# Strassen's scheme for the second product of a squared-ReLU MLP

## The edit

The first product of all 32 tiles runs ahead of the second product, half by half (28 tiles of the first half, the convolution's last product, 4 more tiles, then 32 tiles of the second half). Its squared tiles go to SBUF (two ACT instructions, where there had been three and one of DVE) and are stored to DRAM. The second product of groups 0 to 6 takes four blocks A of a weight unit and four blocks B of the hidden tiles (two contraction blocks by two output blocks by two token halves) and makes seven products of sums in place of eight products. A product is a `part`: two contraction tiles by three passes, six matmuls. Four sums of A for each unit are made by DVE and split by ACT and POOL; four sums of B for each of two tile pairs in a group are made by POOL. The operands are reloaded from DRAM and split by ACT and DVE into 24 slots, one group ahead. Running sums are kept in a PSUM bank, and six of the seven parts are followed by a DVE addition into the residual (product 2 gathers over all seven groups in banks of its own and is added once). Group 7 is worked as before, from reloaded tiles. The waits and addresses that follow from this, and the merging of some semaphores, are left out here.

```diff
-NH = 2 * GT
+LAST = HG - 1
+FILL = 4
+NHR = 4
+NS = 24
+TERMS = {1: ("A11", "B11"), 2: ("A12", "B21"), 3: ("S4", "B22"), 4: ("A22", "T4"), 5: ("S1", "T1"), 6: ("S2", "T2"), 7: ("S3", "T3")}
+INTO = {1: (0, 0), 2: (0, 0), 6: (0, 1), 3: (0, 1), 5: (1, 1), 7: (1, 1), 4: (1, 0)}
+SUMS = ("S1", "S2", "S4", "S3")
...
-    mlp = [[], []]
-    for h in range(2):
-        mlp[h] += [("w1", i, h) for i in range(GT)]
-        for g in range(AHEAD_GROUPS):
-            if g + 1 < AHEAD_GROUPS:
-                mlp[h] += [("w1", (g + 1) * GT + i, h) for i in range(GT)]
-            elif h:
-                mlp[h] += [("w1", (g + 1) * GT + i, h) for i in range(GT)]
-            mlp[h] += [("w2", g, j, h) for j in range(4)]
-    plan += [("pw2", f, 0) for f in range(8)] + [("pa", 7, 1), ("pg", 7, 1)] + mlp[0]
-    plan += [("pw2", f, 1) for f in range(8)] + [("w1", AHEAD_GROUPS * GT + i, 0) for i in range(GT)] + mlp[1]
-    for g in range(AHEAD_GROUPS, HG):
-        if g + 1 < HG:
-            plan += [("w1", (g + 1) * GT + i, 2) for i in range(GT)]
-        plan += [("w2", g, j, 2) for j in range(4)]
+    plan += [("pw2", f, 0) for f in range(8)] + [("pa", 7, 1), ("pg", 7, 1)]
+    plan += [("w1", i, 0) for i in range(4 * HG - FILL)]
+    plan += [("pw2", f, 1) for f in range(8)] + [("w1", i, 0) for i in range(4 * HG - FILL, 4 * HG)]
+    plan += [("w1", i, 1) for i in range(4 * HG)]
+    plan += [("w2", g, j, 2) for g in range(HG) for j in range(4)]
...
+def operands_of(g):
+    if g < LAST:
+        return [(2 * g + r, m) for m in (1, 5, 2, 6, 4, 3, 7) for r in range(2)]
+    return [(2 * g + r, b) for r in range(2) for b in ("B11", "B12", "B21", "B22")]
...
+    def operands_ahead(g):
+        for r in range(2):
+            piece("hq_load", 2 * g + r)
+            yield
+        for _ in range(3):
+            yield
+        todo = operands_of(g)
+        for n, (q, m) in enumerate(todo):
+            if g < LAST and n in (0, 2, 4):
+                for r in range(2):
+                    piece("op_sum", 2 * g + r, {0: 5, 2: 6, 4: 4}[n])
+            if g < LAST and n == 10:
+                while not late_slots[0]:
+                    yield
+                for r in range(2):
+                    piece("op_sum", 2 * g + r, 7)
+            piece("operand", q, m)
+            yield
...
+    def part(n, m):
+        g, j2 = n // 4, n % 4
+        name = ("part", g, j2, m)
+        if m == 1:
+            unit_of[n] = u_get("w2", g, j2, 2)
+        if m == 2:
+            if g == 0:
+                take(Ring([2 + j2]), "part2", j2)
+        else:
+            take(Ring([n % 2 if m in (1, 6, 7, 4) else 6 + n % 2]), *name)
+        piece("part", g, j2, m, unit_of[n])
+        tick(6 * pace[0])
+        if m == 4:
+            u_done(unit_of.pop(n), *name)
+    def part_out(n, m):
+        g, j2 = n // 4, n % 4
+        if m == 2 and g < LAST - 1:
+            return
+        f, h = 2 * j2 + INTO[m][0], INTO[m][1]
+        P.before_part[g, j2, m] = writer.get((f, h))
+        writer[f, h] = ("part2", j2) if m == 2 else ("part", g, j2, m)
+        piece("part_out", g, j2, m)
...
+    def unit_ahead(n, place):
+        q = first + n + 2
+        if q < split[0] or q >= n_units:
+            return
+        if is_summed(UNITS[q]):
+            if place < 4:
+                piece("w_sum", q, SUMS[place])
+                return
+        if place == 4:
+            while loaded[0] <= q:
+                u_load()
+            piece("split", q)
+            split[0] += 1
...
+    for n in range(N):
+        if n % 4 == 0:
+            for _ in ahead_of:
+                pass
+            ahead_of = operands_ahead(n // 4 + 1)
+        order = [(n, 1), (n - 1, 7), (n, 5), (n, 2), (n - 1, 4), (n, 6), (n, 3)]
+        for place, (u, m) in enumerate(order):
+            if u >= 0:
+                part(u, m)
+                for w in waiting:
+                    part_out(*w)
+                waiting = [(u, m)]
+            unit_ahead(n, place)
+            at_ = 7 * (n % 4) + place
+            late_slots[0] = at_ >= 24
+            if at_ >= 3 and at_ % 4 != 2:
+                next(ahead_of, None)
+    for _ in ahead_of:
+        pass
+    part(N - 1, 7)
+    for w in waiting:
+        part_out(*w)
+    part_out(N - 1, 7)
...
-    for g in range(AHEAD_GROUPS, HG):
-        if g + 1 < HG:
-            for i in range(GT):
-                hidden((g + 1) * GT + i, 0, 1)
-            for j2 in range(4):
-                out_pair("w2", "w2_out", g, j2, None)
-        else:
-            sq["last"] = {}
-            out_pair("w2", "w2_out", g, 0, (4,))
-            out_halves("w2", "w2_out", g, (4,), lambda: bg.append(last_norm(0)))
-            drain()
-            bg.append(last_norm(1))
-            drain()
+    sq["last"] = {}
+    out_pair("w2", "w2_out", LAST, 0, (4,), last_part)
+    out_halves("w2", "w2_out", LAST, (4,), lambda: bg.append(last_norm(0)))
...
+            def part(g, j2, m, j):
+                a, b = TERMS[m]
+                n = SUMMED[j]
+                hi, lo = weights(j)
+                if m == 2:
+                    bank, done = start(("part2", j2), g == 0)
+                else:
+                    bank, done = start(("part", g, j2, m))
+                opens = g == 0 if m == 2 else m in (1, 5)
+                if a[0] == "S":
+                    w.wait_ge(sig["s_hi"], n + 1)
+                    hi, lo = SUMH[n % 3], SUML[n % 3]
+                for r in range(2):
+                    q = 2 * g + r
+                    x = SLOT_OF[q, m]
+                    if a[0] == "S":
+                        c = 256 * int(a[1]) - 256 + 128 * r
                     else:
-                        w.wait_ge(sig["hid_hi"], nth["hid", i, h])
-
-                pairs(j, k, f, names, lambda part, h: HID[i % NH][part][h][:, :], wait_hid)
+                        c = 512 * (int(a[2]) - 1) + 256 * r + 128 * (int(a[1]) - 1)
+                    for i, (wt, op) in enumerate(((hi, OPH[x]), (hi, OPL[x]), (lo, OPH[x]))):
+                        if i == 0:
+                            w.wait_ge(sig["op_hi"], nth["operand", q, m])
+                        elif i == 1:
+                            w.wait_ge(sig["op_lo"], nth["operand", q, m])
+                        elif a[0] == "S":
+                            w.wait_ge(sig["s_lo"], n + 1)
+                        else:
+                            wait_low(j)
+                        p = pe.matmul(bank, wt[:, c:c + 128], op[:, :], start=opens and r == 0 and i == 0,
+                                      stop=r == 1 and i == 2, skip_group_check=True)
+                if m == 2 and g < LAST - 1:
+                    p.then_inc(sig["part2"], 1)
+                else:
+                    p.then_inc(done, 1)
...
                 copy(WH[:, slot(q)], RAW[:, slot(q)]).then_inc(sig[f"w_hi{q % NW}"], 1)
+                if q in SUMMED:
+                    n = SUMMED[q]
+                    w.wait_ge(sig["s_sum"], 4 * n + 4)
+                    copy(SUMH[n % 3][:, :], SUMR[n % 3][:, :]).then_inc(sig["s_hi"], 1)
...
-                ac.activation(RL[:, :], BANKS[b], ACT.Relu).then_inc(sig["hid_relu"], 1)
-                w.wait_ge(sig["hid_relu"], n)
-                ac.activation(BANKS[b], RL[:, :], ACT.Square).then_inc(sig["hid_sq"], 1)
-                w.wait_ge(sig["hid_sq"], n)
-                if h:
-                    w.wait_ge(sig["m2_lo"], 16)
-                else:
-                    up_ready(w, 7, 1)
-                    w.wait_ge(sig["m2_lo"], 8)
-                    if i == NH - 1:
-                        w.wait_ge(sig["ptap"], nth["ptap", BY_POOL[1][0], 1, TAPS - 1])
-                if i >= NH:
-                    wait_full(w, "w2_out", i // GT - 2, 7, h)
-                copy(HID[i % NH][0][h][:, :], BANKS[b]).then_inc(sig["hid_hi"], 1)
+                ac.activation(RL[:, :], BANKS[b], ACT.Relu).then_inc(taken[b], 1)
+                wait_taken(w, "hid", i, h)
+                if n > NHR:
+                    w.wait_ge(sig[f"d_back{at_}"], PUT_BACK[at_] + 16 * ((n - 1) // NHR))
+                ac.activation(HR[at_][:, :], RL[:, :], ACT.Square).then_inc(sig["hid_sq"], 1)
+            def operand(q, m):
+                x = SLOT_OF[q, m]
+                wait_operand_slot(w, q, m)
+                wait_hq(w, q)
+                if ("op_sum", q, m) in nth:
+                    w.wait_ge(sig["op_sum"], nth["op_sum", q, m])
+                copy(OPH[x][:, :], raw_operand(q, m)).then_inc(sig["op_hi"], 1)
...
-            def hid_lo(i, h):
-                b, u = use["hid", i, h]
-                n = nth["hid_lo", i, h]
-                w.wait_ge(sig["hid_hi"], n)
-                if i >= NH:
-                    wait_full(w, "w2_out", i // GT - 2, 7, h)
-                tt(HID[i % NH][1][h][:, :], BANKS[b], HID[i % NH][0][h][:, :].bitcast(F32), ALU.subtract).then_inc(taken[b], 1)
+            def operand(q, m):
+                x = SLOT_OF[q, m]
```

(208 more changed lines are left out.)

89 lines of the change are left out of this document (53 added, 36 removed).

## What the kernel has to compute

```python
def sq_relu_mlp(h, w1, w2):
    return jnp.square(jax.nn.relu(h @ w1)) @ w2        # w1 1024 x 4096, w2 4096 x 1024
...
        yl = conformer_conv(hl, rows, *conv_p)
...
    xl = xl + g1_l * yl
    xl = xl + g2_l * sq_relu_mlp(modulate(rms_norm_2(xl, norm2_g[i]), sh2_l, s2_l),
                                 mlp_w1[i], mlp_w2[i])
...
return rms_norm_2(xl, final_g)
```

## Baseline

| | before |
|---|---|
| median of 3 runs | 2042.74 us (2037.37 to 2042.86) |
| span of the profiled execution | 2035.5 us |
| PE busy | 2002.3 us (98%), 10210 matmuls |
| PEld busy | 1682.8 us (83%) |
| DVE busy | 1062.4 us (52%) |
| ACT busy | 814.5 us (40%) |
| POOL busy | 775.0 us (38%) |
| granted PE clock | 1.00 in each stretch read up to 2000 us |
| matmuls of the MLP's second product (L1698) | 3 x 512, first at 1307.6 us, last at 2020.2 us |
| DMA | 215.64 MB, mean 106 GB/s |

### Profiler output for the unedited kernel

How to read it: one execution, slowest core, us unless ns; L and a number is a source line. 1 busy time by engine, 2 the same in 40 slices (tenths; PEclk the granted TensorE clock), 3 DMA queues, 4 the chain that set the end, 5 groups by cost and what they waited for, 6 DMA issues and landing times.

```text
span 2035.5 us, 26356 instructions
## 1 busy us (share of the span) xinstructions
PE 2002.3 (98%) x10210; PEld 1682.8 (83%) x10210; DVE 1062.4 (52%) x1903; ACT 814.5 (40%) x1365; POOL 775.0 (38%) x482
## 2 busy tenths in 40 slices
PE   9999999999999999999999999999999999999997
PEld 7988988988987888888878877788788888888886
DVE  6154455436555465654589978897541211112125
ACT  5423331343434622132365575753544333222311
POOL 4511111112121344353359857794444444222220
PEclk9999999999999999999999999999999999999998
DMA  5301101110112596774345432332223332111112
GB/s 187 104 22 52 46 29 52 48 47 32 48 47 87 182 316 241 244 272 161 110 186 186 175 102 97 96 94 91 92 84 104 98 99 83 50 44 52 52 42 83
DMA packets 69566, 215.64 MB, mean 106 GB/s; under 512 B 7857, under 2 KB 8241, under 8 KB 69313
## 3 DMA queue, kind: packets, MB, share of 16 engines
q1 hardware_dynamic: 55472, 188.26, 27.5%
q10 hardware_dynamic: 13968, 25.70, 3.7%
HBM read 184.56 MB, written 29.36 MB: 105 GB/s over the span
## 4 chain that ended last, share of the span: by engine, by line
PE 60%; DVE 3%; ACT 2%; issue 2%; POOL 1%; POOLq 0%; DVEq 0%; ACTq 0%
PE B L1519 34%; PE B L1698 24%; PE B L1789 1%; DVE HB L2242 1%; POOL WL L2774 0%; PE B L1725 0%; POOL CO L2819 0%; DVE B L2242 0%; DVE RES L2242 0%; DVE TM L2242 0%; ACT CO L2191 0%; PE B L1683 0%; PE B L1772 0%; ACT HB L1914 0%; ACT RES L2146 0%
## 5 line engine op out<-in xcount | busy, mean ns | idle before, releaser
L1519 PE MATMUL B<-HB,WH 128*128 128x512 f32 x2976 | 929.4, 400 | 5.5 <-ACT HB L1914 3.1
L1519 PEld LDWEIGHTS B<-HB,WH 128*128 128x128 f32 x2976 | 546.9, 188 | 124.8 <-issue 15.2
L2774 POOL TENSOR_TENSOR WL<-RAW,WH 128x1024 fp32r<-128x1024 f32 x164 | 394.2, 2407 | 591.2 <-ACT WH L1914 590.1
L1519 PE MATMUL B<-HB,WL 128*128 128x512 f32 x1488 | 562.3, 391 | 1.8 <-POOL WL L2774 1.8
L1914 ACT ACTIVATE WH<-RAW 128x1024 fp32r<-128x1024 f32 x205 | 215.3, 1055 | 454.1 <-DMA RAW<-wall 434.1
L1519 PEld LDWEIGHTS B<-HB,WL 128*128 128x128 f32 x1488 | 279.8, 188 | 62.9 <-POOL WL L2774 3.4
L2772 POOL TENSOR_TENSOR WL<-RAW,WH 128x512 fp32r<-128x512 f32 x82 | 113.5, 1408 | 317.2 <-ACT WH L1914 317.1
L2242 DVE SCALAR_TENSOR_TENSOR RES<-B,modv,RES 128x512 f32<-128x512 f32 x144 | 105.2, 747 | 200.4 <-PE B L1698 176.7
L2242 DVE SCALAR_TENSOR_TENSOR B<-UP,vec,B 128x512 f32<-128x512 f32 x308 | 208.1, 746 | 0.0
L1698 PE MATMUL B<-HIDH,WH 128*128 128x512 f32 x512 | 185.4, 395 | 1.4 <-DVE RES L2242 1.4
L1698 PE MATMUL B<-HIDL,WH 128*128 128x512 f32 x512 | 182.4, 389 | 0.0
(11 more groups left out here) (247 smaller groups left out, 2598.7 us busy)
## 6 DMA issues: line engine op xcount, KB each, us to landing
RAW<-wall SPq DMA_DIRECT2D x204, 512.0 KB, 3.5
MODRAW<-wmod ACTq DMA_DIRECT2D x96, 256.0 KB, 5.1
WH<-parts SPq DMA_DIRECT2D x32, 512.0 KB, 3.2
WL<-parts SPq DMA_DIRECT2D x32, 512.0 KB, 4.1
RES<-xT SPq DMA_DIRECT2D x16, 512.0 KB, 8.3
oscr<-OT SPq DMA_DIRECT2D x32, 256.0 KB, 2.2
OI<-oscr SPq DMA_DIRECT2D x16, 512.0 KB, 5.2
parts<-WH SPq DMA_DIRECT2D x16, 512.0 KB, 5.2
```

The costliest lines, as they stand in the source:

```text
L1519: i = pe.matmul(bank, a[:, ks], hb(part, k, h), start=k == 0 and n == 0, stop=k == 7 and n == 2)
L2774: i = po.tensor_tensor(lo, raw, hi.bitcast(F32), ALU.subtract)
```

## Measured

Run time went up by 1.2%.

| | before | after |
|---|---|---|
| median | 2042.8 us (4 runs, 2037.37 to 2044.71) | 2065.95 us (4 runs, 2060.32 to 2068.16) |
| span of the profiled execution | 2035.5 us | 2066.2 us |
| PE busy, matmuls | 2002.3 us, 10210 | 1987.6 us, 10042 |
| DVE busy | 1062.4 us | 1239.4 us |
| POOL busy | 775.0 us | 923.0 us |

The ratio to the kernel before is 1.0117 (95% interval 1.0094 to 1.0139): slower by 1.2%, 23 us. The 168 matmuls are gone, as the counts show, and still the execution is 30.7 us longer by the spans. (The profiled executions lie further apart than the medians: of the kernel before it is the shortest of four, of the kernel after the longest.)

The account below looks back on a forecast made before the run. TensorE was taken to bound the kernel where the change acts: 2042.7 us, less 38 us for saved matmuls, plus 7 us for DVE holds and 1 us at the second product's start, gave 2013 us, range 2001 to 2030.

Parts of the forecast that it names:

- DVE's time for a unit: Second product, groups 0 to 6: additions 4.5, remainders 2.4, weight sums 1.4 us, together 8.3 us against TensorE's 9.5 us.
- The remainder: DVE's operand remainders in the second product: 3.5 a unit at 0.691 us each, 2.4 us a unit.
- A weight sum: DVE's quarter-size weight sums in the second product: four a unit, each estimated at half of 0.691 us, 1.4 us together.
- The idle time of DVE: Second product: DVE held behind POOL's sums 3 to 4 us a group, costing TensorE 1 us a group, 7 us in all.
- The way to slower that was named: Second product: DVE pays waits on POOL and ACT in full, units take 11.3 us, time 2055 us; slower 0.07.
- The saving: Groups 0 to 6: 28 units fall from 48 to 42 matmuls, 168 fewer at 0.226 us, saving 38 us.
- The first product: It keeps its matmuls; second-half convolution has 28 half units, not 32, but DVE sheds 35 us there: no loss.

## Looking back

### Why the prediction was wrong

The prediction was 2013 us (range 2001 to 2030, faster with a chance of 0.87); the kernel took 2065.95 us.

- **The main cause.** DVE subtracts the rounded high part from each reloaded hidden operand and adds weight quarters; these operations have both inputs in SBUF, and each that begins under a POOL operation that reads SBUF is held until that has ended (remainders: 0.68 us without one, up to 2.66 us with one; weight sums: 0.41 us without one, a mean of 0.54 to 0.66 us in this kernel). TensorE then waits for DVE's additions from PSUM. With POOL's operations replaced by memsets of about the same length that read nothing, the kernel took 2017.9 us, 43 us less by the ratios to the kernel before. Memsets as long as POOL's operations had been in this kernel (2.70 us in place of 2.33) changed nothing: with POOL's sums also reordered it took 1999.8 us with the long ones and 2000.8 us with the short ones. With POOL still reading but DVE's weight sums left out (and POOL's sums reordered) it took 2028.2 us, 31 us less than with the reordering alone, though then ACT and POOL had no sums to wait for either.
- **The step that failed** is DVE's time for a unit, 8.3 us, which was to fit under TensorE's 9.5 us: "Both fit, DVE at 88%; with DVE and POOL both nearly full before, TensorE still ran gapless". What POOL's reads do to DVE was put at nothing. The stretch of the profile of the kernel before that this leaned on, 1320 to 1360 us, is one in which DVE's convolution taps and additions take one input from PSUM: 0.747 us each beside a POOL that is 97% busy. That says nothing of operations with two SBUF inputs. The remainder was priced at 0.691 us from the old one, whose input lay in PSUM; the new one reads the hidden tile back into SBUF, and took 1.03 to 1.24 us on average. A weight sum was put at half of that, 0.35 us, and takes 0.41 undisturbed. In all, undisturbed, DVE's time is even less than the 8.3 us: with POOL's operations as memsets and its sums reordered DVE was busy 163.1 us in the 200 us from 1700 us, in which TensorE issued 893 matmuls or 21.3 units, so 7.7 us. In the kernel after it is 231.0 us in 280 for 23.4 units, so 9.9 us.
- **The trace of the kernel before held the sign.** It has a few DVE operations with two SBUF inputs. Of the eight below seven took 0.68 to 0.69 us; one began under a POOL operation, took 1.60 us and ended 0.55 us behind it, at 1451.88 against 1451.33 us (first the tile view, then a line each of DVE's and POOL's timelines):

```profile
L2239 DVE TENSOR_TENSOR HB<-COB,HB x8: 678/691/1602, 1444.8 to 1456.9; 128x512 fp32r<-128x512 f32 x8
...
1450.28 1.60 DVE L2239 TENSOR_TENSOR HB<-COB,HB 128x512 fp32r<-128x512 f32 x1
...
1448.91 2.42 POOL L2774 TENSOR_TENSOR WL<-RAW,WH 128x1024 fp32r<-128x1024 f32 x1 [5.68 <-ACT WH L1914]
```

- **The idle time of DVE** was put at 3 to 4 us once a group, held behind POOL's sum of a hidden operand, passed on only in part, 7 us in all. The hold behind POOL's sum is there as foretold (14.5 us from 1700 to 1980 us, five times 2.9). But with the waits for ACT's high parts (15.8 us), for TensorE (16.2 us) and for a load (2.1 us), DVE was idle 49 us of 280, 2.1 us a unit. A DVE that works 9.9 us a unit has no room for this under TensorE's 9.5 us; that busy and idle time add up to the 12.0 us of a unit is no proof, as they do on every engine, and part of the idle time is a wait for TensorE itself.
- **The way to slower that was named**, a DVE that falls short and units of 11.3 us, is what came, with 12.0 us; but its reason there was waits on POOL and ACT, and slower as a whole had a chance of 0.07. Taking away the wait on POOL's sums by reordering them, alone, left the time at 2059.4 us, by the ratio to the kernel before not told apart from the change (1.0109 against 1.0117).
- **The saving was right.** 168 matmuls left TensorE's queue, and with the contention and the hold both gone (POOL's operations as memsets that read nothing, its six sums of a group put together) the kernel took 2000.8 us, 37 us under the kernel before, against 38 forecast. That kernel leaves out real low parts and sums, so it shows what the change could give and not how to get it.
- **The first product was right.** With the whole first product ahead of the second, its tiles stored to DRAM, and fewer half units for the convolution to hide behind, TensorE had issued 8330 matmuls by 1600 us, against 8332 before.
- **Not foreseen, and not the cause: the clock.** Some of TensorE's stops were followed by stretches at half clock, 37.5 us in the stage. At half speed 18.8 us of work is lost in them; but the reordered kernel had only 13.7 us of such stretches and its ratio to the kernel before was no different. What the dips cost for themselves is open: among the four executions of the change the mean granted clock went from 0.992 to 0.986 and the time from 2060.3 to 2068.2 us, but where in the kernel those clocks differed was not traced.

### What to carry to other kernels

Taking work off TensorE pays only if the engines that feed it keep up, so add up each one's time a unit with durations measured under the same company: the same sources (PSUM or SBUF) and the same neighbour. Moving an operand from PSUM to SBUF can make a DVE operation of unchanged size longer, once POOL reads SBUF beside it; where DVE is near full, a POOL that reads less was worth more here (43 us) than a better order (nothing). An input left in PSUM should help too, as the additions' steady 0.74 us suggests, but no run tried it. And one limit can hide another: putting POOL's sums together gave nothing before the contention was gone and 17 us after.

### What the runs showed of the hardware

- DVE and POOL: a DVE operation with two SBUF inputs that begins under a POOL operation that reads SBUF waits for its end. A 128x512 one then ends 0.55 us behind it (1755.54 against 1754.99 us; and a remainder from 1790.24 to 1791.91 us beside POOL sums that ended at 1791.36), a 128x256 one 0.28 us behind it (32 weight sums in the stage). The additions into the residual, with an input in PSUM, took 0.73 to 0.75 us throughout. Beside POOL memsets, which only write, 56 remainders took 0.678 to 0.694 us: both halves of the rule of the Trainium skill's page "SBUF — State Buffer", section "Who interferes with whom", hold here. POOL pays too: its low part of a weight sum took 2.82 to 2.86 us in the 19 cases in which such a DVE operation was under way as it began, and 2.39 to 2.42 us in the other nine.
- TensorE's clock: behind some stops the matmuls come at half speed for a while. In the kernel after, 1738 to 1750 us (start us, length us, idle before):

```profile
1738.79 0.40 PE L1941 MATMUL B<-OPH,WL 128*128 128x512 f32 x1
1742.71 0.80 PE L1941 MATMUL B<-OPH,SUMH 128*128 128x512 f32 x1 [3.52 <-DVE RES L2473]
1743.30 0.63 PE L1941 MATMUL B<-OPL,SUMH 128*128 128x512 f32 x1
1743.73 0.63 PE L1941 MATMUL B<-OPH,SUML 128*128 128x512 f32 x1
...
1749.04 0.40 PE L1941 MATMUL B<-OPH,WH 128*128 128x512 f32 x1
1749.28 0.39 PE L1941 MATMUL B<-OPL,WH 128*128 128x512 f32 x1
```

  Starts are 0.43 us apart and later 0.24 and 0.23, the two levels of 1.2 and 2.4 GHz. The profile's granted clock for the slow stretch says the same: it is 0.50 (window of the lines of L1941; busy us of PE and PEld, PEclk, DMA share, GB/s):

```profile
1741.90:1748.73 6.83, 6.02 (x14) 4.77 (x15) 0.50 0.00 0
```

  Not every stop does this. In the stage of the kernel after TensorE had 24 waits and eight half-clock stretches: they came behind the nine waits of 1.8 us or more (two of these share one stretch), and none behind the 15 of up to 1.5 us. With POOL's sums reordered, though, several waits of 2.6 us (at 1782 and 1830 us for two) were followed by none. With DVE's weight sums left out as well TensorE had 26 waits from 1655 to 1985 us, none over 1.4 us, and no half-clock stretch at all in the stage. The Trainium skill, page "TensorE: Matmul & The Clock Gate", section "HAM oscillation — how this bites in real kernels", describes a kernel that falls back to the lower clock at every wait for data and pays for each; here that is so of the longer waits of the kernel after, up to 3.5 us, and not of every wait.
